# Keys' RMS factors as row scale of the exponentials, rope tables straight to place, four row buffers, gMLP layer norm folded, and own tiles 5 to 8 transposed between the query groups

## The chip, the cores and the metric

The kernel runs on the 8 cores of one Trainium2 chip. No core sends anything to another: each computes one eighth of the tokens from start to end and reads all inputs from HBM. The metric is the device time of the slowest core, in microseconds (us). Engines are named as in the profile: PE is TensorE's matrix multiply (PEld its weight load), DVE VectorE, ACT ScalarE, POOL GpSimd, SP SyncE, the engine that issues most transfers. POOL issues the transfers of weights and of x transposed.

## The reference

One encoder layer of width 2048 over 8192 tokens. The input is RMS-normalised and projected by one matrix to queries, keys and values (1024 columns each) and two gMLP halves. Cut to what matters:

```python
h = _rmsnorm(x, pre_mix_g); proj = h @ w_in           # q, k, v, gu, gv
q, k = rope(q), rope(k)                               # 16 maps of 64 each, cos and sin of the position
s = einsum(q, k) * 64 ** -0.5; p = softmax(s)         # over all 8192 keys
w = p[map 0] - lam * p[map 1]                         # a pair of maps for each of 8 heads
attn = _rmsnorm(w @ v, subln_g) * (1 - lambda_init)
vn = _layernorm(gelu(gv), gmlp_ln_g, gmlp_ln_b)
y = einsum('gpq,nqgc->npgc', w_s, vn) + b_s           # in blocks of 128 positions, 8 groups of 128 columns
gmlp = gelu(gu) * y
x = x + _rmsnorm(concat(attn, gmlp) @ w_out, post_mix_g)
x = x + _rmsnorm((silu(h2 @ w_gate) * (h2 @ w_up)) @ w_down, post_ffn_g)   # h2 = _rmsnorm(x, pre_ffn_g)
```

The RMS factor of a token, called r below, is a number for each row of x. It commutes with the projections, so the kernel multiplies x without it and applies r later.

## The kernel before

Each core owns 1024 tokens (8 tiles of 128) and needs keys and values of all 8192. The order of every engine is written out by hand, with waits on semaphores between them; nothing is scheduled by a planner.

**Start.** Rows of the own 8 tiles are loaded (`own_row`), cast to bf16 by DVE (`own_cast`, L875), squared and summed by ACT (`own_square`, L618), transposed by PE (`own_turn`, L272), and copied from PSUM half by ACT (`half_slices`, L626) and half by DVE (`odd_slices`, L883) into xc0 (tiles 0 to 3) and xc1 (tiles 4 to 7). Between tiles 3 and 4 stand the values (L291), keys (L299) and queries (L317) of the first 512 own tokens. ACT copies each raw group out (L605) and DVE turns it (`rope`, L916 to L926: a shuffle, two products with a table, a sum). `r_cols` (ACT, Ln and Exp) makes r from the sums, `r_parts` (DVE), `r_rows` (PE, L281) and `r_rows_out` (ACT) turn it into a row that is the same on all partitions.

**gMLP.** 16 gate groups follow (`gate_columns`, L339, 16 matmuls each), then for each of 8 tiles two groups of value columns (L350), and two tiles behind them the mixing over positions (`spatial`, 8 matmuls of 128x128, L362). ACT takes the GELU with its sum (L693) and the sum of squares (L698); DVE makes mean and variance (L1006 to L1009), ACT the reciprocal root (L700, L702), DVE then subtracts and scales (L1011), multiplies by the gain lnG (L1012) and adds lnB (L1013). The mixed tile is added to the bias bsb (L1019) and multiplied with the gate (L1023). lnG, lnB and bsb are rows broadcast to 128 partitions; SP issues them behind the stores of the second table half (`store_tables(1)`), and DVE's first layer norm waits for all three (`s_gc` 48, L1026). The second half of the queries (L317) ends this part.

**Attention.** 32 steps of 8 units each: 16 chunks of 512 keys for heads 0 to 3 (pass 1), again for heads 4 to 7 (pass 2). A unit is one head and 512 queries: PE makes scores (L378), ACT their exponentials (L709, two for each half unit), PE multiplies them with the values (L393), DVE adds the result to oacc (L1051). Between them PE makes keys and values of the next chunk from x transposed (L417, L420); ACT evicts them (L605, L611), DVE turns the keys. The rope tables of a chunk carry r of its keys: rows of x are loaded into two buffers (`load_row`), DVE sums squares (`row_ssq`, L906), ACT makes r, SP stores it (`store_r`) and loads it back broadcast with cosines and sines into `stage` (`load_stage`, 9 transfers), and POOL multiplies (`tables`, L1223, L1225) into tabr. POOL's weight loads of the second pass (wk's into `rows`, wq's) stand in step 13. The output projection and the FFN follow.

The own rows' conditions, on which the start rests:

```python
            if t >= 4:
                e.wait_ge(s_cast, t - 3 if t < 6 else t - 1)
                e.wait_ge(s_oq0, t - 3 if t < 6 else t - 1)
```

The functions that the change touches:

## Time and profile before

| | us |
|---|---|
| two runs | 3035.07, 3035.59; median 3035.33 |
| profiled execution, slowest core 7 | 3036.05, of which span 3034.5 |
| spans of the 8 cores | 3012.1 to 3034.5 |
| PE busy in the span | 2925.9 (96%) |
| DVE, ACT, POOL busy | 1331.2, 1392.6, 220.6 |
| exponentials (L709) | 1024 of 1023 ns, 991.2 in all |

PE is busy for 96% of the span. All of what it isn't lies before and in the gMLP part, at the ends of the passes and in the tail: the 40 slices of the profile show tenths of 5, 7, 9, 8 for PE at the start and 9 in all slices behind them but the last. The profiled execution is 0.7 us above the median.

### The profile page before, as it was taken

Reading aid. Unit: us, or ns where it says so; the run is one execution under the profiler, and the core shown is the slowest. Engines: PE = TensorE matmul, PEld = TensorE weight load, DVE = VectorE, ACT = ScalarE, POOL = GpSimd, SP = SyncE. Lnnn points to the kernel's source line nnn. Section 1 sums busy time; section 2 is a strip of 40 time slices with the busy share of each in tenths; the row PEclk is TensorE's granted clock in tenths of the full one; section 3 lists DMA queues with packets and bytes.
Section 4 is the critical chain, followed back from the end, with each engine's and each line's share of the span. In section 5 each row is a group of like instructions: output and inputs, shape, how many; then the busy total and the mean of one; then the engine's idle time right before and its main releaser. Section 6 shows DMA issues by size and latency. Waiting matters only on the chain.

```text
span 3034.5 us, 57265 instructions; the slowest of 8 cores (3012.1 to 3034.5 us)
## 1 busy us (share of the span) xinstructions
PE 2925.9 (96%) x20248; PEld 1457.5 (48%) x20248; DVE 1331.2 (44%) x2464; ACT 1392.6 (46%) x1805; POOL 220.6 (7%) x299
## 2 busy tenths in 40 slices
PE   5798999999999999999999999999999999999998
PEld 2344555555555545555555555544444444444443
DVE  5747555555555475434344343555103030212116
ACT  3355666666666656666666666743000000000013
POOL 1000000001010111001010100000000000000000
PEclk8799999999999999999999999999999999999999
DMA  9732575656575532433131322433853526263534
GB/s 190 180 91 84 132 141 133 150 118 142 126 140 107 106 77 48 93 72 77 40 73 44 66 51 42 99 126 125 151 86 60 94 39 114 42 111 56 97 98 167
DMA packets 68237, 302.49 MB, mean 100 GB/s; under 512 B 15232, under 2 KB 15360, under 8 KB 46976
## 3 DMA queue, kind: packets, MB, share of 16 engines
q0 software_dynamic: 29952, 161.76, 32.7%
q1 hardware_dynamic: 38016, 137.07, 13.5%
q8 instruction: 179, 2.93, 0.5%
q14 instruction: 90, 0.74, 0.1%
HBM read 438.49 MB, written 22.05 MB: 152 GB/s over the span
## 4 chain that ended last, share of the span: by engine, by line
PE 88%; DVE 4%; DMA 3%; issue 2%; ACT 2%; POOL 0%; SPq 0%; DVEq 0%; ACTq 0%; POOLq 0%
PE ps L553 20%; PE ps L393 16%; PE ps L420 14%; PE ps L417 14%; PE ps L572 10%; PE ps L378 9%; PE ps L512 2%; PE ps L517 2%; DMA rows<-x_rows 1%; PE ps L423 1%; DMA oacc<-pos 1%; DMA kvb<-bs 1%; PE ps L299 0%; DVE fin L906 0%; DMA sin_s<-kvb 0%
## 5 line engine op out<-in xcount | busy, mean ns | idle before, releaser
L709 ACT ACTIVATE eb<-ps 128x1024 bf16<-128x1024 f32 x1024 | 991.2, 1023 | 275.1 <-PE ps L378 274.8
L1051 DVE TENSOR_TENSOR oacc<-ps,oacc 128x387 f32<-128x387 f32 x720 | 326.6, 509 | 627.9 <-PE ps L393 627.9
L393 PEld LDWEIGHTS ps<-kvb,eb 128*128 128x128 bf16 x8192 | 467.2, 98 | 228.3 <-issue 226.3
L393 PE MATMUL ps<-kvb,eb 128*128 128x129 bf16 x8192 | 559.8, 221 | 11.2 <-DVE oacc L1051 6.9
L378 PE MATMUL ps<-qt,kvb 64*128 64x512 bf16 x2048 | 312.6, 382 | 10.9 <-ACT eb L709 10.4
L792 ACT ACTIVATE sgt<-ps 128x512 f32<-128x512 f32 x44 | 26.3, 597 | 496.8 <-PE ps L553 496.8
L417 PE MATMUL ps<-xc,rows 128*128 128x512 bf16 x1024 | 241.2, 379 | 0.0
L420 PE MATMUL ps<-wk,xc 128*128 128x512 bf16 x1024 | 241.2, 379 | 0.0
L417 PE MATMUL ps<-xc,wk 128*128 128x512 bf16 x960 | 229.0, 382 | 0.0
L420 PE MATMUL ps<-wv,xc 128*128 128x512 bf16 x960 | 226.8, 379 | 0.0
L378 PEld LDWEIGHTS ps<-qt,kvb 64*128 64x128 bf16 x2048 | 60.0, 94 | 227.3 <-issue 226.6
L605 ACT ACTIVATE krope<-ps 128x512 f32<-128x512 f32 x144 | 85.9, 597 | 163.4 <-PE ps L417 125.2
L611 ACT ACTIVATE kvb<-ps,sm 128x512 bf16<-128x512 f32 x128 | 87.7, 688 | 147.8 <-PE ps L420 131.6
L792 ACT ACTIVATE stage<-ps 128x512 f32<-128x512 f32 x44 | 26.3, 597 | 271.6 <-PE ps L553 271.6
L417 PEld LDWEIGHTS ps<-xc,rows 128*128 128x128 bf16 x1024 | 95.1, 98 | 91.5
L420 PEld LDWEIGHTS ps<-wk,xc 128*128 128x128 bf16 x1024 | 95.1, 98 | 91.5
L906 DVE SCALAR_TENSOR_TENSOR fin<-rows 128x2048 bf16<-128x2048 f32 x56 | 128.7, 2298 | 11.6 <-DMA rows<-x_rows 11.6
L417 PEld LDWEIGHTS ps<-xc,wk 128*128 128x128 bf16 x960 | 89.6, 99 | 88.1 <-issue 4.3
L572 PE MATMUL ps<-oacc,onb 128*128 128x512 bf16 x512 | 131.4, 379 | 0.0
L572 PE MATMUL ps<-oacc,xc 128*128 128x512 bf16 x512 | 131.4, 379 | 0.0
L420 PEld LDWEIGHTS ps<-wv,xc 128*128 128x128 bf16 x960 | 89.0, 98 | 84.9
L1197 POOL DMA_DIRECT2D xc<-x_t x120 | 65.5, 564 | 757.7 <-PE ps L420 755.6
(247 smaller groups left out, 3026.2 us busy)
## 6 DMA issues: line engine op xcount, KB each, us to landing
rows<-x_rows SPq DMA_DIRECT2D x62, 1024.0 KB, 9.2
xc<-x_t POOLq DMA_DIRECT2D x120, 512.0 KB, 12.3
oacc<-w_down POOLq DMA_DIRECT2D x8, 2048.0 KB, 24.3
tabr<-w_gu POOLq DMA_DIRECT2D x15, 1024.0 KB, 9.8
krope<-w_gu POOLq DMA_DIRECT2D x15, 1024.0 KB, 10.0
eb<-w_gu POOLq DMA_DIRECT2D x14, 1024.0 KB, 9.9
oacc<-x_rows SPq DMA_DIRECT2D x8, 1024.0 KB, 6.8
x_s<-oacc SPq DMA_DIRECT2D x8, 1024.0 KB, 5.4
```

The costliest lines, as they stand in the source:

```text
L378: ins = e.matmul(ps[:, 2 * i + m, :], KT_(s, h, m, 2 * half + i), qt[m * 64:(m + 1) * 64, s // 16 * 4 + h, qc * 512:(qc + 1) * 512], start ...
L393: ins = e.matmul(ps[:, b, c:c + 129], eb[:, B % 2, i, a * 128:(a + 1) * 128], vb[:, s % 2, 2 * half + i, h, 0:129], start=first and a % 3 ...
L417: ins = e.matmul(ps[:, 7, :], WK[p][:, k, i * 128:(i + 1) * 128], xbuf[n % 2][:, k, :], start=k == 0, stop=k == KC - 1)
L420: ins = e.matmul(ps[:, 7, :], xbuf[n % 2][:, k, i * 128:(i + 1) * 128], WV[p][:, k, :], start=k == 0, stop=k == KC - 1)
L553: ins = e.matmul(ps[:, 2 * w + v % 2, :], gup[c % 3][:, w, k, :], h2T(k)[:, tc * 512:(tc + 1) * 512], start=k == 0, stop=k == KC - 1)
L572: ins = e.matmul(ps[:, 4 + n, :], actT[g % 3][:, c, t * 128:(t + 1) * 128], wdp[g % 3][:, c, n * 512:(n + 1) * 512], start=g == gs[0] and ...
L605: e.activation(kraw[no % 2], ps[:, bank, :], AF.Copy).then_inc(s_pe, 1)
L611: e.activation(vb[:, n % 2, t, :, 0:128], ps[:, bank, :].rearrange("p (h d) -> p h d", d=128), AF.Copy, scale=rcol[:, c:c + 1]).then_inc(s ...
L709: e.activation(eb[:, B % 2, i, :], ps[:, 2 * i:2 * i + 2, :].rearrange("p a b -> p (a b)"), AF.Exp, scale=0.125).then_inc(s_ex, 1)
L906: e.scalar_tensor_tensor(sqjunk, rows[:, i % 2, :], 1.0, rows[:, i % 2, :], ALU.mult, ALU.mult, accum_out=ssq[:, i:i + 1]).then_inc(s_ssq, 1)
L1051: e.tensor_tensor(dst, ps[:, 4 + i, 0:w], dst, ALU.add).then_inc(s_oa, 1)
L1197: return e.dma_start(out=dst[:, 4 * j:4 * j + 4, :], in_=as_slot(src)[:, 4 * j:4 * j + 4, :])
```

## The change

- PE's order: the own tiles 4 and 5 (the fifth and sixth) are transposed between the query groups 1, 2 and 3 instead of behind all four. DVE's fourth key rope goes behind the casts of tiles 4 and 5, and its fourth query rope behind the gains of the gate weights. Row 6 is loaded into the upper half of qt right behind row 5; row 7 waits for cast and square of tile 4 alone.
- gMLP layer norm: one instruction subtracts and scales straight into bf16. The gain is applied behind the mixing, as a scalar for each partition, in eight operations of 128x128 that add the bias too; the bias of the norm goes through the mixing once (`spatial_bias`, 8 matmuls behind the value columns of tile 1) and is added to bsb. lnG is no longer broadcast, lnB is loaded by POOL's queue behind wsT. The statistics of a tile stand ahead of the output of the tile two before it.
- Keys: for chunks 2 to 15 in both passes the exponential's scale is rk = 0.125 r of the key's row (a column for each 128 keys) instead of the constant 0.125, and the tables are loaded by SP straight into tabr; `stage`, `store_r` and POOL's products for these chunks are gone. The tables of the own chunks are stored once (tab_s) and loaded again for chunks 16 and 17.
- Row buffers: four instead of two (the two of `rows`, the upper half of qt, onb). The sums of squares of chunk 2 leave the gate loop for step 0, those of chunk n stand in step n - 2.
- wq's load of the second pass stands in step 12; POOL's load of the second value weights no longer waits for the four sums of squares of chunk 2.

```diff
-    lnG, lnB = ebf[:, 0:2048].bitcast(F32), ebf[:, 2048:4096].bitcast(F32)
+    lnbw = kvb[:, 3072:4096]
...
-            rows[:, 0, :], rows[:, 1, :], rows[:, 0, :], rows[:, 1, :]]
+            rows[:, 0, :], rows[:, 1, :], flat(qt)[:, 4096:8192].bitcast(F32), rows[:, 0, :]]
+    rowb = [rows[:, 0, :], rows[:, 1, :], flat(qt)[:, 4096:8192].bitcast(F32), onf]
...
+        def spatial_bias():
+            e.wait_ge(s_ws, 32)
+            e.wait_ge(s_pe, 6)
+            for g in range(8):
+                ins = e.matmul(ps[:, 4 + g // 4, (g % 4) * 128:(g % 4 + 1) * 128], lnbw[:, g * 128:(g + 1) * 128],
+                               wsT[:, g * 128:(g + 1) * 128], start=True, stop=True)
+            ins.then_inc(s_gmm, 1)
...
-                e.wait_ge(s_ws, 16)
-                e.wait_ge(s_pe, 6)
+                e.wait_ge(s_bias, 1)
...
-        for h in range(4):
-            start_queries(0, h)
-        for t in range(4, 8):
-            own_turn(t)
+        start_queries(0, 0)
+        start_queries(0, 1)
+        own_turn(4)
+        start_queries(0, 2)
+        own_turn(5)
+        start_queries(0, 3)
+        own_turn(6)
+        own_turn(7)
         r_rows(1)
...
             value_columns(t, 0)
             value_columns(t, 1)
+            if t == 1:
+                spatial_bias()
...
+            if n >= 2:
+                e.wait_ge(s_r, n + 1)
+                e.activation(rk[:, 4 * n:4 * n + 4], rcol[:, 4 * n:4 * n + 4], AF.Copy, scale=0.125).then_inc(s_rk, 1)
...
         evict_raw("Q", 0, 0, 0)
+        evict_raw("Q", 0, 1, 1)
         half_slices(4)
-        evict_raw("Q", 0, 1, 1)
         own_square(6)
         half_slices(5)
         evict_raw("Q", 0, 2, 2)
-        own_square(7)
         half_slices(6)
         evict_raw("Q", 0, 3, 3)
+        own_square(7)
         half_slices(7)
...
-        r_cols(2)
...
-                e.wait_ge(s_gmm, t - 1)
+                e.wait_ge(s_gmm, t)
...
+            n = B // 16 % 16
+            if B % 16 == 0 and 2 <= B // 16 < 16:
+                e.wait_ge(s_rk, n - 1)
             for i in range(2):
+                c = 4 * n + 2 * (B % 2) + i
                 e.wait_ge(s_sc, 2 * B + i + 1)
...
                 e.activation(eb[:, B % 2, i, :], ps[:, 2 * i:2 * i + 2, :].rearrange("p a b -> p (a b)"), AF.Exp,
-                             scale=0.125).then_inc(s_ex, 1)
+                             scale=0.125 if n < 2 else rk[:, c:c + 1]).then_inc(s_ex, 1)
         def o_rstd(F):
...
-        e.wait_ge(s_vln, NT)
...
-                if u == 1 and 3 <= s + 2 < 16:
-                    r_cols(s + 2)
+                if u == 1 and 2 <= s + 1 < 16:
+                    r_cols(s + 1)
...
-            e.wait_ge(s_row[i % 2], 16 * (i // 2 - 3))
+            e.wait_ge(s_row[t], 16 * (n - 1))
...
+            if n + qc < 2:
+                e.wait_ge(s_tb, n + qc + 1)
+            else:
+                e.wait_ge(s_tl[tb], tab_value(n + qc))
...
-            rope("K", 0, j)
+            if j < 3:
+                rope("K", 0, j)
         own_cast(4)
         own_cast(5)
+        rope("K", 0, 3)
...
-        rope("Q", 0, 3)
         odd_slices(7)
         r_parts(1)
         for k in range(KC):
             gain(slotA, k, s_gw[0], 16, s_gwg[0])
+        rope("Q", 0, 3)
...
-            if G < 4:
-                row_ssq(2, G)
...
-        def gmlp_ln(t):
-            gv = gvt[t % 2]
+        def gmlp_stats(t):
             mean, var = lnmean[:, t:t + 1], lnvar[:, t:t + 1]
             e.wait_ge(s_lsq, t + 1)
...
             e.scalar_tensor_tensor(var, lnsq[:, t:t + 1], 1.0 / 1024, var, ALU.mult, ALU.subtract).then_inc(s_lvar, 1)
+        def gmlp_norm(t):
             e.wait_ge(s_lrs, t + 1)
-            e.wait_ge(s_lc, lc.up(e.tensor_scalar(gv, gv, mean, var, ALU.subtract, ALU.mult)))
-            e.wait_ge(s_lc, lc.up(e.tensor_tensor(gv, gv, lnG, ALU.mult)))
-            e.tensor_tensor(vlnb[t % 2], gv, lnB, ALU.add).then_inc(s_vln, 1)
+            e.tensor_scalar(vlnb[t % 2], gvt[t % 2], lnmean[:, t:t + 1], lnvar[:, t:t + 1], ALU.subtract,
+                            ALU.mult).then_inc(s_vln, 1)
         def gmlp_out(t):
...
-            e.tensor_tensor(ytmp, ps[:, 4:6, :].rearrange("p a b -> p (a b)"), bsb, ALU.add).then_inc(s_yt, 1)
+            for g in range(8):
+                c = slice(g * 128, (g + 1) * 128)
+                ins = e.scalar_tensor_tensor(ytmp[:, c], ps[:, 4 + g // 4, (g % 4) * 128:(g % 4 + 1) * 128], lngc[:, g:g + 1],
+                                             bsb[:, c], ALU.mult, ALU.add)
+            ins.then_inc(s_yt, 1)
...
-        e.wait_ge(s_gc, 48)
         e.wait_ge(s_gu, 16)
         for t in range(NT):
+            if t == 2:
+                e.wait_ge(s_gc, 16)
+                e.wait_ge(s_gmm, 1)
+                e.tensor_tensor(bsb, ps[:, 4:6, :].rearrange("p a b -> p (a b)"), bsb, ALU.add).then_inc(s_bias, 1)
+            gmlp_stats(t)
+            if t == 2:
+                e.wait_ge(s_bias, 1)
             if t >= 2:
                 gmlp_out(t - 2)
-            gmlp_ln(t)
+            gmlp_norm(t)
...
-                if s <= 12 and u >= 4:
-                    row_ssq(s + 3, u - 4)
+                if s <= 13 and u >= 4:
+                    row_ssq(s + 2, u - 4)
...
+            e.wait_ge(s_osin, 2)
+            e.wait_ge(s_rbe, n + 1)
+            c = slice(n * 512, (n + 1) * 512)
+            e.tensor_tensor(tabr[:, n, 0, :], own_cos[:, c], rown[n], ALU.mult)
+            e.tensor_tensor(tabr[:, n, 1, :], own_sin[:, c], rown[n], ALU.mult).then_inc(s_tb, 1)
         tables(0)
         e.wait_ge(s_tst[0], 12 * 16)
         slot(slotB, win_d[7]).then_inc(s_gw[1], 16)
...
-        e.wait_ge(s_ssq, 4)
+        e.wait_ge(s_cast, 8)
+        e.wait_ge(s_oq0, 8)
         slot(rows_w, win_d[9]).then_inc(s_gw[3], 16)
         e.wait_ge(s_gm, 8)
         slot(slotA, win_d[8]).then_inc(s_gw[2], 16)
         e.wait_ge(s_tst[1], 12 * 16)
         e.dma_start(out=wsT, in_=wsT_d).then_inc(s_ws, 16)
+        e.dma_start(out=lnbw, in_=row(lnb_d)).then_inc(s_ws, 16)
...
+            if s == 12:
+                for j in range(4):
+                    piece(wq, win_d[1], j).then_inc(s_wq[j], 16)
             if s == 13:
                 e.wait_ge(s_ssq, 56)
                 for j in range(4):
                     piece(rows_w, win_d[3], j).then_inc(s_wk[j], 16)
...
-                    piece(wq, win_d[1], j).then_inc(s_wq[j], 16)
...
+                e.wait_ge(s_cast, t - 3 if t < 7 else 5)
+                e.wait_ge(s_oq0, t - 3 if t < 7 else 5)
+            e.dma_start(out=xrow[t], in_=xrow_d[t * 128:(t + 1) * 128, :]).then_inc(s_own[t % 4], 16)
...
         def load_row(n, t):
+            if n == 2 and t < 2:
+                e.wait_ge(s_gm, 32)
+            elif n == 2:
+                e.wait_ge(s_cbs, 32)
+            else:
+                e.wait_ge(s_ssq, 4 * (n - 3) + t + 1)
             i = 4 * n + t
...
-            e.dma_start(out=rows[:, i % 2, :], in_=xrow_d[i * 128:(i + 1) * 128, :]).then_inc(s_row[i % 2], 16)
...
+            e.dma_start(out=rowb[t], in_=xrow_d[i * 128:(i + 1) * 128, :]).then_inc(s_row[t], 16)
+        def load_table(n):
+            b, c = n % 2, slice(n % 16 * 512, (n % 16 + 1) * 512)
             if n == 2:
...
+            elif n == 18:
+                e.wait_ge(s_rp, rope_no("Q", 16, 3) + 1)
+            else:
+                e.wait_ge(s_rp, rope_no("K", n - 2, 3) + 1)
...
+            if n in (16, 17):
+                e.dma_start(out=tabr[:, b].rearrange("p a t -> p (a t)"), in_=tab_s[b]).then_inc(s_tl[b], 16)
+            else:
+                for m in range(2):
+                    for q in range(2):
+                        part, freq = slice(m * 64 + q * 32, m * 64 + q * 32 + 32), slice(q * 16, q * 16 + 16)
...
         own_row(5)
+        own_row(6)
         store_tables(0, tabA)
-        own_row(6)
         own_row(7)
...
         store_tables(1, tabB)
         e.wait_ge(s_tst[1], 12 * 16)
-        e.dma_start(out=lnG, in_=row(lng_d)).then_inc(s_gc, 16)
-        e.dma_start(out=lnB, in_=row(lnb_d)).then_inc(s_gc, 16)
         e.dma_start(out=bsb, in_=row(bs_d)).then_inc(s_gc, 16)
-        store_r(0)
-        store_r(1)
...
+        e.wait_ge(s_tb, 2)
+        for b in range(2):
+            e.dma_start(out=tab_s[b], in_=tabr[:, b].rearrange("p a t -> p (a t)")).then_inc(s_ts, 16)
+        load_table(2)
+        load_row(2, 0)
+        load_row(2, 1)
...
+        load_row(2, 2)
+        load_row(2, 3)
+        for n in range(3, 16):
+            load_table(n)
+            for t in range(4):
+                load_row(n, t)
         for n in range(16, NSTEP):
-            load_stage(n)
+            load_table(n)
```

On PE around the own tiles (eb is the cast tile, identb the identity, xc the transposed x, wq the query weights); before:

```order
6 L317 MATMUL ps<-xc,wq 128x512 x64
7 L272 MATMUL ps<-identb,eb 128x128 x64
8 L281 MATMUL ps<-identb,stage 128x128 x12
9 L339 MATMUL ps<-xc,oacc 128x512 x256
```

and now:

```order
6 L325 MATMUL ps<-xc,wq 128x512 x32
7 L280 MATMUL ps<-identb,eb 128x128 x16
8 L325 MATMUL ps<-xc,wq 128x512 x16
9 L280 MATMUL ps<-identb,eb 128x128 x16
10 L325 MATMUL ps<-xc,wq 128x512 x16
11 L280 MATMUL ps<-identb,eb 128x128 x32
12 L289 MATMUL ps<-identb,stage 128x128 x12
13 L347 MATMUL ps<-xc,oacc 128x512 x256
```

Two of the four transposes of 16 now stand ahead of the last two query groups; the gates (L339, now L347) follow the same rows as before.

On DVE for one tile of the layer norm (sm holds the small columns, kvb the bias row, eb the broadcast gain and bias); before:

```order
137 L1006 TENSOR_REDUCE sm<-sm 128x1
138 L1007 TENSOR_SCALAR sm<-sm 128x1
139 L1008 TENSOR_TENSOR sm<-sm 128x1
140 L1009 SCALAR_TENSOR_TENSOR sm<-sm 128x1
141 L1011 TENSOR_SCALAR oacc<-oacc,sm 128x1024
142 L1012 TENSOR_TENSOR oacc<-oacc,eb 128x1024
143 L1013 TENSOR_TENSOR oacc<-oacc,eb 128x1024
144 L1019 TENSOR_TENSOR oacc<-ps,kvb 128x1024
145 L1023 TENSOR_TENSOR qt<-oacc,qt 128x4x128
146 L1023 TENSOR_TENSOR onb<-oacc,onb 128x4x128
```

and now:

```order
144 L1036 TENSOR_REDUCE sm<-sm 128x1
145 L1037 TENSOR_SCALAR sm<-sm 128x1
146 L1038 TENSOR_TENSOR sm<-sm 128x1
147 L1039 SCALAR_TENSOR_TENSOR sm<-sm 128x1
148 L1052 SCALAR_TENSOR_TENSOR oacc<-ps,sm,kvb 128x128 x8
149 L1058 TENSOR_TENSOR qt<-oacc,qt 128x4x128
150 L1058 TENSOR_TENSOR onb<-oacc,onb 128x4x128
151 L1043 TENSOR_SCALAR oacc<-oacc,sm 128x1024
```

Two passes of 128x1024 are gone, one has become eight of 128x128, and the output of the tile two before stands between the statistics and the norm.

## Rows read from the trace of the kernel before

**Rows 1.** Span and mean granted clock of single cores.

```profile
core 1: 3033.2 us, clock 0.990
core 7: 3034.5 us, clock 0.985
```

**Rows 2.** Core 7 by stretch: length, busy time by engine, granted clock, DMA share, GB/s.

```profile
core 7: us, PE busy (x) PEld busy (x) DVE busy (x) ACT busy (x) POOL busy (x), PEclk, DMA share, GB/s
72.00:117.30 45.30, 24.80 (x141) 12.77 (x138) 33.88 (x75) 17.88 (x24) 0.66 (x2) 0.70 0.92 237
117.30:174.40 57.10, 57.07 (x257) 25.58 (x258) 42.36 (x88) 15.77 (x20) 5.96 (x5) 0.97 0.61 138
174.40:267.60 93.20, 78.16 (x387) 35.93 (x385) 53.82 (x92) 50.20 (x88) 0.00 (x0) 0.95 0.16 51
267.60:1060.00 792.40, 786.46 (x6689) 412.75 (x6689) 449.75 (x793) 533.86 (x625) 75.33 (x99) 1.00 0.61 129
```

**Rows 3.** Timeline of PE ahead of the gates: start, duration, line, idle before.

```profile
82.66 13.43 PE L317 MATMUL ps<-xc,wq 128*128 128x512 bf16 x52 [1.80 <-DVE wq L897]
102.42 1.01 PE L272 MATMUL ps<-identb,eb 128*128 128x128 bf16 x8 [0.19 <-DVE xc L883]
117.33 4.97 PE L339 MATMUL ps<-xc,oacc 128*128 128x512 bf16 x14 [0.95 <-DVE oacc L897]
```

**Rows 4.** Timeline of ACT, squares of own tiles and the last half slice.

```profile
86.12 1.91 ACT L618 ACTIVATE fin<-rows 128x2048 bf16<-128x2048 f32 x1 [1.95 <-DMA rows<-x_rows]
...
105.98 1.91 ACT L618 ACTIVATE fin<-rows 128x2048 bf16<-128x2048 f32 x1 [4.42 <-DMA rows<-x_rows]
...
110.15 1.02 ACT L626 ACTIVATE xc<-ps 128x1024 bf16<-128x1024 bf16 x1 [0.77 <-PE ps L272]
```

**Rows 5.** Timeline of DVE: a cast, the start of a rope, the next copy.

```profile
97.84 1.22 DVE L875 CAST eb<-rows 128x2048 bf16<-128x2048 f32 x1
...
98.98 0.72 DVE L916 STREAM_SHUFFLE krope<-krope 128x512 f32<-128x512 f32 x1
...
101.59 0.68 DVE L883 COPY xc<-ps 128x1024 bf16<-128x1024 bf16 x1
```

**Rows 6.** Timeline of SP: rows 6 and 7; the second tables' first store.

```profile
87.19 1.49 SPq L1325 DMA_DIRECT2D rows<-x_rows  x2
...
156.57 0.33 SPq L1338 DMA_DIRECT2D cos_s<-eb  x1
```

**Rows 7.** Groups of PE and timeline of PE in the layer norm part.

```profile
L362 PE MATMUL ps<-kvb,oacc 128*128 128x128 bf16 x64 | 5.7, 240 | 15.0 <-DVE oacc L1019 10.8 <-DVE oacc L1013 4.2
...
174.37 3.62 PE L350 MATMUL ps<-oacc,xc 128*128 128x512 bf16 x16
177.82 3.62 PE L350 MATMUL ps<-rows,xc 128*128 128x512 bf16 x16
...
243.12 0.61 PE L362 MATMUL ps<-kvb,oacc 128*128 128x128 bf16 x8 [1.42 <-DVE oacc L1019]
243.57 3.62 PE L317 MATMUL ps<-xc,wq 128*128 128x512 bf16 x16
```

**Rows 8.** Timeline of DVE: the first layer norm, a gain product.

```profile
192.63 0.15 DVE L1006 TENSOR_REDUCE sm<-sm 128x1 f32<-128x2 f32 x1 [16.64 <-DMA kvb<-bs]
...
203.57 1.23 DVE L1012 TENSOR_TENSOR oacc<-oacc,eb 128x1024 f32<-128x1024 f32 x1
```

**Rows 9.** Groups: small operations of DVE, mean ns in front of the second bar.

```profile
L1070 DVE SCALAR_TENSOR_TENSOR fin<-fin 128x128 f32<-128x128 f32 x64 | 18.9, 352 | 1.7
```

**Rows 10.** DMA issues: queue, count, KB, median us to landing.

```profile
kvb<-bs SPq DMA_DIRECT2D x1, 512.0 KB, 18.2
kvb<-wsT POOLq DMA_DIRECT2D x1, 256.0 KB, 11.7
```

**Rows 11.** Timeline and waits of PE in the attention.

```profile
905.76 2.06 PE L393 MATMUL ps<-kvb,eb 128*128 128x129 bf16 x16 [2.43 <-DVE oacc L1051]
...
PE ps L378 <- ACT eb L709: 10.4, 14, 2.0
```

**Rows 12.** ACT's exponentials, and one operation with constant scale (L650) and a column's (L652).

```profile
L709 ACT ACTIVATE eb<-ps 128x1024 bf16<-128x1024 f32 x1024 | 991.2, 1023 | 275.1 <-PE ps L378 274.8
...
L650 ACT ACTIVATE onb<-oacc,sm x1: 1149/1149/1149, 33.4 to 33.4; 128x1024 f32<-128x1024 f32 x1
...
L652 ACT ACTIVATE onb<-oacc,sm x1: 1242/1242/1242, 37.7 to 37.7; 128x1024 f32<-128x1024 f32 x1
```

More of the change, by code:

```diff
@@ L61, in rope_no, with tab_value @@
     return 84 + 4 * (n - 17) + i
+def tab_value(n):
+    return 16 * sum(1 if m in (16, 17) else 8 for m in range(2 + n % 2, n + 1, 2))
 class Count:
@@ L1286, in _ @@
             if s in (15, 31):
-                for u in range(2 if s == 15 else 0, 8):
+                for u in range(8):
                     map1(s // 16 * 8 + u, s * 8 + u)
```

114 lines of the change are left out of this document (31 added, 83 removed).

## The prediction

> **What bounds the kernel now.** I read the spans of the cores first: the slowest is core 7 with 3034.5 us, core 1 is 1.3 us behind it [rows 1], so what follows is worked out for core 7 and holds for the time if the others move alike. Then the table by stretch [rows 2]. The reader should see two kinds of stretch in it. In the gates, 117.3 to 174.4, PE is busy for 57.07 of 57.10 us, and in the first attention pass for 786.46 of 792.40: nothing that other engines do there can pay unless PE waits for it. Ahead of the gates PE is busy for 24.8 of 45.3 us at a granted clock of 0.70, and in the layer norm part for 78.16 of 93.20. The gain must come from these two stretches and from the few single waits of the attention.
>
> **The own tiles.** PE ends the first query groups at 82.66 + 13.43 = 96.1 and turns tiles until the gates start at 117.33; one half tile takes 1.01 us [rows 3]. What it waits for is row 7, which SP issues together with row 6 at 87.19 [rows 6] and which lands at 105.98, 18.8 us later; ACT had then been idle 4.42 us for it [rows 4]. From the landing to the gates 11.35 us go by.
>
> The fourth key rope moves behind the two casts. A rope is 101.59 - 98.98 = 2.6 us of DVE, a cast 98.98 - 97.84 = 1.15, a copy 0.6 to 0.7 [rows 5]. So the cast of tile 4, for which the load of row 7 waits, ends 2.6 us earlier and SP issues at 84.6. Row 6 now leaves right behind row 5 and doesn't share this moment. Row 6's cast ran at 97.84 without a wait, so the first row of the old pair took at most 97.84 - 87.19 = 10.65 us, the second 18.8. These are the two ends for a row that is alone: landing at 95.2 to 103.4; I take 96, near the first, because half of the bytes of that moment are gone.
>
> With the row there, DVE sets the pace from the landing of row 5, 86.12 [rows 4]: three casts (1.15 each), four ropes (the fourth key's and three queries', since the fourth query rope goes behind the gains; 2.6 each), and copies of three tiles (0.65 each) make 3.5 + 10.4 + 2.0 = 15.8, so 101.9. PE's own work ends earlier: 96.1 for the queries and, with about 1 us for a tile in the midst of them, some 3.5 of turning, so 99.7. From the start of ACT's last half slice to the gates it took 117.33 - 110.15 = 7.2 us before [rows 3, 4] (the slice, a table load, r, its parts, PE's broadcast, the copy out), and this stays: 109.1. I add 0.4 for a wait between DVE and PE and take **109.5**, 7.8 earlier. If the row lands at 103.4, a cast, a turn (1.0) and the 7.2 follow: 112.8. The fourth query rope (2.6 us of DVE) now stands beside the gates, where DVE is busy for 42.4 of 57.1 us and also loses four sums of squares, so it is hidden; were it not, the second gate group would wait for at most these 2.6.
>
> **The gates.** 57.1 us before and after, since PE has no gap there [rows 2].
>
> **The layer norm.** A group of value columns or queries takes 177.82 - 174.37 = 3.45 us, a mixing 243.57 - 243.12 = 0.45 [rows 7]. Without waits the part is 16 x 3.45 + 4 x 3.45 + 8 x 0.45 = 72.6; it takes 93.2. The waits in front of the mixing are 15.0 of the rest, 10.8 for the output add (L1019) and 4.2 for the norm [rows 7]; the last 5.6 is work behind waits at the lower clock, for the granted clock is 0.95 here against 1.00 later [rows 2]. Where they come from: DVE starts the first norm at 192.63 after 16.64 us of idling, when the bias row lands [rows 8], and then needs, tile for tile, more than PE: 4 statistics (about 1.0), 0.9, 1.23, 1.23, 1.22 and 1.3 us and a wait of 2 us for the reciprocal root.
>
> The change takes the two products of 1.23 us out of each tile [rows 8], and puts the output of the older tile where DVE waited for ACT. The add becomes eight operations of 128x128. The nearest row has 352 ns for one from SBUF [rows 9], 2.8 us for eight against 1.22 for one pass. So DVE has 1.0 + 2.8 + 1.3 + 0.9 = 6.0 us for a tile, ACT 50.20 / 8 = 6.3 [rows 2], PE 7.35: PE becomes the bound. The Trainium skill ("VectorE: DVE Perf Modes", section "The TRN2 errata") speaks against such small tiles: each instruction pays a fixed cost, and its cycle table gives about 0.26 us for 128 elements from PSUM; by it the eight would be an estimated 2.1 us, and the part comes out the same, since both are below PE's 7.35.
>
> The sum is then 72.6 + 0.45 for the mixing of the norm's bias = 73.05, plus what I leave of the waits: 1.5 us ahead of tile 6's mixing (only one query group stands between the last norm and it) and 1.3 at the lower clock behind it: **76** instead of 93.2. With none of these it is 73; with twice as much, 79.
>
> It needs the constants. PE wants wsT and the norm's bias 57.1 + 13.8 = 70.9 us behind the start of the gates, DVE the other bias about then. Before, the first store of the second tables was issued at 156.57, 39.2 behind the start of the gates [rows 6], held up by DVE, which had four sums of squares of 2.3 us between the angles; these are gone, so the stores leave up to 5 us earlier, and the constants, behind them, at some 51. A broadcast of 512 KB took 18.2 us beside two others, wsT 11.7 [rows 10]; with one broadcast fewer I take 11.7 to 18.2 again: landing at 63 to 69, a cover of 2 to 8 us.
>
> **The attention.** It takes 3034.5 - 267.6 = 2766.9 us [rows 1, 2]. Its largest single wait is 2.43 us at 905.76 [rows 11]: DVE's add is late since DVE stood waiting for a row of x; PE then runs about 1.9 us at the lower clock. Four row buffers, and sums one step later, take that away: -4.3. The waits for exponentials are 10.4 in 14 [rows 11]; those of step 15 lie at weight loads that now come a step earlier, perhaps -3.
>
> Against it, the scale by a column makes an exponential longer. The rows have 1149 ns with a constant and 1242 with a column [rows 12]: 0.093 us more for 128x1024. For 14 chunks, 2 passes, 32 exponentials each: 896 x 0.093 = 83 us more of ACT. It is hidden: in the first pass ACT is idle for 792.4 - 533.9 = 258.5 us [rows 2]. A unit has 6.55 us of PE (792.4 over 121 units) and 4.77 of ACT, which becomes 5.14. I leave +1 to 2 for it and for the additional Copy of r in each step. POOL's products and SP's stores go and were waited for by nobody. Rest: **2761**; bounds 2757 (both gains and 3 more) and 2767 (nothing).
>
> **Sum.** 109.5 + 57.2 + 76 + 2761 = 3003.7 of span; 1.5 us lie around the span in the profiled execution (3036.05), so 3005.2. The median of the runs is 0.7 below that execution; I state **3005**. A verdict needs 2%, 61 us: the change is far from that.
>
> **Rivals.**
>
> Forecast as above: 2998 to 3010, chance 0.62. The ends are the layer norm at 73 and the rest at 2757 (-7), and the row late with the norm at 79 (+6).
>
> Tiles turned in a slower order: PE has waits between short groups there, and the clock of 0.70 in this stretch [rows 2] shows that it is already at 1.2 GHz for much of it. If the last two query groups run at the lower level, they cost 6.9 more and each half tile 1.01 instead of half of it: 96.1 + 6.9 + 7 x 1.01 + 7.2 = 117.3, so nothing is left of the 7.8 and the time is 3013. For it: the groups now wait for each other; against it: 32 matmuls stand between the turns. The Trainium skill ("TensorE: Matmul & The Clock Gate", section "HAM oscillation — how this bites in real kernels") says that waits between groups of matmuls send the clock down again; by that rule this is the likely case. With a late row 7 it gives 3009 to 3013; chance 0.13.
>
> Constants late: if the two broadcasts take the 18.2 us or more behind stores that come no earlier (39.2 + 16 + 18.2 = 73.4), PE waits 3 us at the bias mixing and runs some 2 at the lower clock: 3008 to 3012. For it: the norm's bias lies third in line behind wsT; against: one transfer fewer. The skill ("DMA: Bandwidth & Descriptors", section "Issuing engines are not separate DMA queues") says that another issuing engine gives no other DMA engines; by it the move to POOL's queue gains nothing here. Chance 0.12.
>
> Better than thought: no wait in the layer norm (73), row 7 early and PE's bound (107), rest 2757: 2994 to 2998. Chance 0.07.
>
> The gain is given back, or the change does not do what it says: PE ahead of the scores is 25 us earlier, but the transfers of x and rows then collide with table loads straight to place that each key rope waits for, and every chunk's first score waits. 31 such loads, 0.5 to 1 us each, take back 15 to 30 us: 3020 to 3035. Before, the tables had a stage ahead of them; now a table can be loaded only when the chunk two before it has been turned, which is still a step (52 us) ahead. Chance 0.04.
>
> Slower: the column scale makes ACT the bound. It decides from (6.55 - 4.77) / 4 = 0.45 us more for an exponential; the row has 0.093. If it were 0.55 more, a unit would be 4.77 + 2.2 = 6.97, 0.42 above PE's, and 224 units make +94: 3099. Nothing in the rows speaks for a price five times that of [rows 12], but these are other functions than Exp and read SBUF, not PSUM. Chance 0.02.
>
> **How the numbers follow.** The likeliest case gives the time, 3005. The range must leave out no more than 2 in 10; from 2995 it takes in most of the better case, and up to 3018 both middle rivals: 2995 to 3018. Faster by over 2% (below 2975) needs twice the gain of any case: 0.01. Slower by over 2%: 0.02. Within: 0.97.
>
> **What would show it.** The gates start near 109.5 and row 7 lands before 100; the first scores follow 133 us later, with less than 5 us of waits before the mixings; the constants land before PE asks for them. An exponential has about 1.115 us and PE's wait for them stays near 10 us. No wait of over 2 us stands at step 12. If the exponentials are at 1.4 us or longer, or key ropes wait for tables, I am wrong in kind; if the gates start after 113, in the order of the own tiles.

## The result, and the profile after

The changed kernel takes 3004.56 us (median; 3003.88 to 3005.72) against 3035.59 us (3032.83 to 3038.6); the ratio is 0.9897, with a 95% interval of 0.9884 to 0.9911. It is 1.0% faster, clear of the uncertainty and far from 2%. (Both kernels have disturbed runs, up to several hundred us longer and with cores at a lower granted clock; such runs are left out of every number here.) The profiled execution took 3003.88 us, of which 3002.3 span.

Spans and granted clocks after, of four cores:

```profile
core 0: 2999.1 us, clock 0.993
...
core 2: 3002.3 us, clock 0.990
...
core 4: 2998.5 us, clock 0.994
...
core 7: 2998.9 us, clock 0.994
```

The spans of all 8 now lie within 3.8 us; before they lay within 22.4. (In other executions it is 2.7 to 6.0 now and 15.5 to 34.2 before, and which core is the slowest changes.) Core 7 gained 35.6 us, core 0 13.0 and core 2 only 10.7. So the change did not make eight equal cores faster by 30 us: each gained about 11 at least, and the slow ones also lost what only they had paid. Cut at the first gate, the first value column and the first scores of each core, and averaged over the 8 cores (us, range in brackets):

| | start to gates | gates | norm part | attention and rest |
|---|---|---|---|---|
| before | 113.5 (109.7 to 119.8) | 56.9 | 89.4 (84.2 to 96.0) | 2762.3 (2757.3 to 2768.3) |
| after | 107.2 (105.6 to 108.4) | 57.2 | 75.2 (75.2 to 75.3) | 2760.3 (2759.5 to 2761.2) |

Core 7 after, by stretch, with the columns of [rows 2]:

```profile
72.00:107.10 35.10, 22.40 (x137) 11.46 (x137) 29.71 (x67) 17.30 (x22) 0.69 (x2) 0.80 0.90 226
107.10:163.80 56.70, 56.70 (x256) 25.45 (x257) 38.04 (x86) 16.43 (x21) 6.52 (x6) 0.97 0.61 132
163.80:239.00 75.20, 73.48 (x393) 35.11 (x391) 42.95 (x128) 47.04 (x83) 0.00 (x0) 1.00 0.12 42
239.00:1031.40 792.40, 788.33 (x6720) 414.35 (x6720) 456.34 (x812) 576.90 (x644) 38.31 (x73) 1.00 0.56 133
```

In the norm part PE's idle time fell from 15.0 to 1.7 us and the granted clock rose from 0.95 to 1.00, the upper level throughout. Ahead of the gates the clock is 0.80, not 0.70. Timeline of PE and DVE there (core 7), against [rows 3, 5]:

```profile
92.11 1.06 PE L280 MATMUL ps<-identb,eb 128*128 128x128 bf16 x16
93.00 3.62 PE L325 MATMUL ps<-xc,wq 128*128 128x512 bf16 x16
96.45 1.06 PE L280 MATMUL ps<-identb,eb 128*128 128x128 bf16 x16
98.33 0.61 PE L280 MATMUL ps<-identb,eb 128*128 128x128 bf16 x8 [0.82 <-ACT xc L651]
100.51 0.61 PE L280 MATMUL ps<-identb,eb 128*128 128x128 bf16 x8 [1.57 <-DVE xc L911]
104.71 1.44 PE L289 MATMUL ps<-identb,stage 128*128 128x128 bf16 x12 [3.60 <-DVE stage L920]
107.09 5.08 PE L347 MATMUL ps<-xc,oacc 128*128 128x512 bf16 x16 [0.94 <-DVE oacc L925]
...
84.37 1.23 DVE L903 CAST eb<-rows 128x2048 bf16<-128x2048 f32 x1 [1.80 <-DMA rows<-x_rows]
...
95.93 1.22 DVE L903 CAST eb<-rows 128x2048 bf16<-128x2048 f32 x1
```

A whole tile of 16 transposes takes 1.06 us between query groups, where a half took 1.01 [rows 3]. The cast of tile 7 (95.93) waits for nothing; its row was issued at 82.70 and had landed at 95.6. What PE waits for now is r of the second 512 tokens: 3.60 + 0.94 us. The 16 matmuls of the first gate group behind these waits take 5.08 us; 16 of a query group take 3.62. Groups and issues after, with the columns of [rows 9, 10, 12]:

```profile
L1052 DVE SCALAR_TENSOR_TENSOR oacc<-ps,sm,kvb 128x128 f32<-128x128 f32 x64 | 17.3, 344 | 0.1
L378 PE MATMUL ps<-kvb,oacc 128*128 128x128 bf16 x64 | 4.9, 219 | 1.7 <-DVE oacc L1052 1.6
L738 ACT ACTIVATE eb<-ps,sm 128x1024 bf16<-128x1024 f32 x896 | 947.9, 1112 | 189.3 <-PE ps L394 189.3
L738 ACT ACTIVATE eb<-ps 128x1024 bf16<-128x1024 f32 x128 | 123.8, 1023 | 33.5 <-PE ps L394 33.5
...
kvb<-bs SPq DMA_DIRECT2D x1, 512.0 KB, 5.6
kvb<-lnb POOLq DMA_DIRECT2D x1, 256.0 KB, 10.9
```

### The profile page after: what moved, and what is told of

The parts are those of the page before. It is cut to its first block, busy times and chain, and to the rows that moved or that the text cites. A ratio compares the mean times of both kernels' runs of the same rounds, so it can differ in the third digit from the quotient of the medians.

```text
span 3002.3 us, 56693 instructions; the slowest of 8 cores (2998.5 to 3002.3 us)
## 1 busy us (share of the span) xinstructions
PE 2897.0 (96%) x19890; PEld 1456.4 (49%) x20256; DVE 1314.2 (44%) x2505; ACT 1473.3 (49%) x1817; POOL 142.0 (5%) x240
## 4 chain that ended last, share of the span: by engine, by line
PE 94%; issue 2%; DVE 2%; DMA 1%; ACT 1%; POOL 0%; SPq 0%; DVEq 0%; ACTq 0%; POOLq 0%
PE ps L575 20%; PE ps L409 17%; PE ps L436 14%; PE ps L433 14%; PE ps L594 10%; PE ps L394 9%; PE ps L347 2%; PE ps L539 2%; PE ps L358 2%; PE ps L534 2%; PE ps L439 1%; DMA oacc<-pos 1%; PE ps L325 1%; PE ps L307 0%; DMA sm<-cols 0%
## 5 line engine op out<-in xcount | busy, mean ns | idle before, releaser
L738 ACT ACTIVATE eb<-ps,sm 128x1024 bf16<-128x1024 f32 x896 | 947.8, 1111 | 189.2 <-PE ps L394 189.2
L394 PE MATMUL ps<-qt,kvb 64*128 64x512 bf16 x2048 | 315.0, 382 | 14.8 <-ACT eb L738 13.4
L436 PE MATMUL ps<-wk,xc 128*128 128x512 bf16 x962 | 228.0, 379 | 3.3
L433 PE MATMUL ps<-xc,rows 128*128 128x512 bf16 x961 | 227.8, 379 | 3.3
L436 PE MATMUL ps<-wv,xc 128*128 128x512 bf16 x900 | 213.8, 379 | 3.2
L433 PE MATMUL ps<-xc,wk 128*128 128x512 bf16 x900 | 213.8, 379 | 3.2
L738 ACT ACTIVATE eb<-ps 128x1024 bf16<-128x1024 f32 x128 | 123.8, 1022 | 33.5 <-PE ps L394 33.5
```

The costliest lines, as they stand in the source:

```text
L394: ins = e.matmul(ps[:, 2 * i + m, :], KT_(s, h, m, 2 * half + i), qt[m * 64:(m + 1) * 64, s // 16 * 4 + h, qc * 512:(qc + 1) * 512], start ...
L433: ins = e.matmul(ps[:, 7, :], WK[p][:, k, i * 128:(i + 1) * 128], xbuf[n % 2][:, k, :], start=k == 0, stop=k == KC - 1)
L436: ins = e.matmul(ps[:, 7, :], xbuf[n % 2][:, k, i * 128:(i + 1) * 128], WV[p][:, k, :], start=k == 0, stop=k == KC - 1)
L738: e.activation(eb[:, B % 2, i, :], ps[:, 2 * i:2 * i + 2, :].rearrange("p a b -> p (a b)"), AF.Exp, scale=0.125 if n < 2 else rk[:, c:c + ...
```

## The experiments

The first eight start from the changed kernel; the last two improve on it. Stages are means over the 8 cores of one profiled execution each, cut as above.

**Own tiles and rows as before.** Core of the edit on PE (DVE, ACT and the rows' loads follow):

```diff
-        start_queries(0, 0)
-        start_queries(0, 1)
-        own_turn(4)
...
+        for h in range(4):
+            start_queries(0, h)
+        for t in range(4, 8):
+            own_turn(t)
```

> The kernel after the change, with the own tiles as before: four query groups, then four tiles turned; rows 6 and 7 loaded as a pair behind the casts of tiles 4 and 5; key rope 3 ahead of the casts, query rope 3 ahead of the last copy. My theory (the late pair of rows and DVE's order cost the 8 to 9 us ahead of the gates): the gates start at 115 to 118 instead of 105.6 to 108.4, everything behind moves with them, time 3012 to 3014. Rival (the start is earlier because other loads of this time have gone): gates stay at 106 to 109 and the time at 3005.

It took 3012.78 us, in a single run. The gates start at 113.2 on average (109.0 to 119.0), the other stages don't move (57.3, 75.2, 2760.5). I had 115 to 118 for the start; the spread of the old start is back. The second row of the pair took 8.3 to 20.4 us to land, and the two cores with the longest landings, 20.4 and 18.4, start their gates last, at 119.0 and 116.7.

**Only the loads of rows 6 and 7 as before:**

```diff
-                e.wait_ge(s_cast, t - 3 if t < 7 else 5)
+                e.wait_ge(s_cast, t - 3 if t < 6 else t - 1)
...
-        own_row(6)
         store_tables(0, tabA)
+        own_row(6)
```

> The kernel after the change with rows 6 and 7 loaded as before (row 6 behind the table stores and the cast of tile 4, row 7 behind the cast of tile 5), the turning order left as changed. My theory (the lateness of row 7 sets the gates' start on the cores where it lands late, DVE's order on the others): row 7 lands 15 to 19 us behind 85 to 87, that is at 101 to 106, and the gates start 9.4 us behind it, 110 to 115; mean 112 against 113.2 with the old turning order and 107.2 as changed. Rival (DVE's order alone counts): 107 to 108.

It took 3005.4 and 3011.7 us; the second is the profiled one. The gates start at 109.1 on average: on seven cores at 106.7 to 109.6, on core 6 at 115.7. On that core SP was late and issued both rows together, and DVE stood waiting for the second (SP, then DVE's cast of tile 7):

```profile
87.16 0.35 SPq L1355 DMA_DIRECT2D qt<-x_rows  x1
87.66 0.35 SPq L1355 DMA_DIRECT2D rows<-x_rows  x1
...
105.81 1.23 DVE L903 CAST eb<-rows 128x2048 bf16<-128x2048 f32 x1 [6.57 <-DMA rows<-x_rows]
```

My 112 was too late: on the other seven cores row 7 was issued by itself at 85.7 to 88.0 and had landed by 94.7 to 98.9. So of the 6.0 us that the start gains on average, 4.1 are the order of turns and ropes, 1.9 the rows. Where a pair does land late, it is the rows that decide, and the time is the slowest core's; in the run of 3005.4 us no core was held up so (the longest span is 3003.9).

**The layer norm as before** (two products, one add, three broadcasts, waits for all):

```diff
-            e.tensor_scalar(vlnb[t % 2], gvt[t % 2], lnmean[:, t:t + 1], lnvar[:, t:t + 1], ALU.subtract,
-                            ALU.mult).then_inc(s_vln, 1)
+            e.wait_ge(s_lc, lc.up(e.tensor_scalar(gv, gv, lnmean[:, t:t + 1], lnvar[:, t:t + 1], ALU.subtract, ALU.mult)))
+            e.wait_ge(s_lc, lc.up(e.tensor_tensor(gv, gv, lnG, ALU.mult)))
+            e.tensor_tensor(vlnb[t % 2], gv, lnB, ALU.add).then_inc(s_vln, 1)
...
+        e.wait_ge(s_gc, 48)
         e.wait_ge(s_gu, 16)
```

> The kernel after the change, with the layer norm as before: gain and bias as broadcast rows in two products of 1.23 us for each tile, one add of 1.22 us for the output, DVE's first norm waits for three broadcasts. My theory (about half of the 18 us were the products, the other half the constants' lateness, and the constants now come earlier since the table stores leave earlier): the part from the first value column to the first scores takes 86 to 90 us instead of 75.2, time 3016 to 3020. Rival 1 (all 18 us belong to the norm's own form): 92 to 94 us, 3022 to 3024. Rival 2 (all was lateness): 76 to 79 us, 3005 to 3009.

3012.51 us (3011.77 to 3016.73). The part takes 84.2 us on every core, below the 86 to 90 that I had. DVE's first norm waits for ACT's sum of squares, not for a broadcast:

```profile
173.03 0.16 DVE L1028 TENSOR_REDUCE sm<-sm 128x1 f32<-128x2 f32 x1 [7.67 <-ACT oacc L713]
```

84.2 is also what the best core had before. So the form of the norm costs 9.0 us on all cores, and what is left of the old part, 0 to 12 us by core (5.2 on average), I put down to the lateness of the constants. On core 7 of this kernel the three broadcasts were issued from 158.75 on and took 5.1, 7.4 and 10.5 us; before they were issued from 172.96 on, and the last took 18.2 [rows 10]. That they leave earlier because DVE's four sums of squares are gone from between the angles is argued; no run puts these back.

**Only the two products back**, on data that lie in place:

```diff
-            e.tensor_scalar(vlnb[t % 2], gvt[t % 2], lnmean[:, t:t + 1], lnvar[:, t:t + 1], ALU.subtract,
-                            ALU.mult).then_inc(s_vln, 1)
...
+            e.wait_ge(s_lc, lc.up(e.tensor_tensor(gv, gv, ebf[:, 0:2048].bitcast(F32), ALU.mult)))
+            e.tensor_tensor(vlnb[t % 2], gv, ebf[:, 2048:4096].bitcast(F32), ALU.add).then_inc(s_vln, 1)
```

> The kernel after the change with the two passes of 128x1024 put back into each norm of a tile, on data that lie in place already (the second tables instead of gain and bias, so the mixed values are not the reference's); nothing waits for a broadcast. My theory (DVE then needs 6.0 + 2.5 = 8.5 us for a tile against PE's 7.35, so DVE is the bound): the part takes 84 us instead of 75.2, time 3014. Rival (the passes were hidden and only the wait for the constants counted): 76 us, 3005.

3012.7 us (3010.69 to 3013.4); the part takes 82.2 us, on all cores 82.0 to 82.6. The passes of 1.23 us are worth 7.0 of the 9.0 us; the other 2.0 are left for the order of statistics and outputs and the single add, which no run tells apart. I had 84; that the first and last tiles don't pay is my reading.

**A constant scale for all exponentials:**

```diff
-                             scale=0.125 if n < 2 else rk[:, c:c + 1]).then_inc(s_ex, 1)
+                             scale=0.125).then_inc(s_ex, 1)
```

> The kernel after the change with the constant 0.125 as scale of all exponentials (keys of chunks 2 to 15 then lack their RMS factor). My theory (a column costs 0.089 us for an exponential, and PE waits for it only in step 31, which has no projections between the scores): 32 x 0.089 = 2.8 us less, 3002. Rival 1 (hidden everywhere): 3005. Rival 2 (paid everywhere): 896 x 0.089 = 80 us less, 2925.

3001.28 to 3004.3 us, median 3001.96: 2.6 us less, about as expected, though the runs of the two kernels overlap. The steps tell it more surely, and it is not in step 31. Cut further, at PE's first and last query projection of the second pass, its last projection of keys or values and its first output projection (us, means over the cores):

| | first scores to step 15 | step 15 | steps 16 to 30 | step 31 | behind it |
|---|---|---|---|---|---|
| before | 801.1 (797.3 to 805.7) | 80.3 | 788.5 | 44.4 | 1048.1 |
| after | 800.1 (800.1 to 800.2) | 79.7 | 786.4 | 45.5 | 1048.6 |
| constant scale | 798.0 | 80.0 | 786.4 | 45.3 | 1049.7 |

**The constant in step 31 alone:**

```diff
-                             scale=0.125 if n < 2 else rk[:, c:c + 1]).then_inc(s_ex, 1)
+                             scale=0.125 if n < 2 or B // 16 == 31 else rk[:, c:c + 1]).then_inc(s_ex, 1)
```

> The kernel after the change with the constant 0.125 as scale in step 31 alone (the keys of the last chunk of pass 2 then lack their RMS factor there). My theory (the column's 0.089 us is paid in step 31, where PE has no projections between the scores, 32 x 0.089 = 2.8 us, and hidden elsewhere): the rest behind the first scores falls from 2760 to 2758 us on every core, as with the constant everywhere, time 3002 to 3003. Rival (it is paid in small parts over the 28 steps): the rest stays at 2760.

3002.48 to 3005.49 us; first scores to step 15 800.4, step 31 45.0, all from the first scores on 2759.8. My theory falls: step 31 gives at most 0.5. Since steps 16 to 30 take 786.4 with either scale, the column costs nothing there. In pass 1 the step itself tells, measured from one making of r to the next on ACT (the value that most steps have): **52.43 us before, 52.74 after, 52.55 with the constant scale**; in steps 16 to 30 786.4 / 15 = 52.43. Only pass 1 makes r of the next keys. Timeline of ACT after, in the unit that does it:

```profile
307.37 0.60 ACT L630 ACTIVATE krope<-ps 128x512 f32<-128x512 f32 x1 [1.01 <-PE ps L433]
307.86 0.29 ACT L618 ACTIVATE sm<-sm 128x4 f32<-128x4 f32 x1
308.24 0.21 ACT L620 ACTIVATE sm<-sm 128x4 f32<-128x4 f32 x1
308.54 0.21 ACT L623 ACTIVATE sm<-sm 128x4 f32<-128x4 f32 x1
308.68 1.94 ACT L738 ACTIVATE eb<-ps 128x1024 bf16<-128x1024 f32 x2
```

Three small operations, 0.8 us in all, stand between an eviction and the exponentials that PE wants next. With two of them and the short exponential PE didn't notice; with the Copy added a step is 0.12 longer, with the longer exponential as well 0.31. This is tested by the last experiment.

**Two row buffers instead of four:**

```diff
-    rowb = [rows[:, 0, :], rows[:, 1, :], flat(qt)[:, 4096:8192].bitcast(F32), onf]
+    rowb = [rows[:, 0, :], rows[:, 1, :], rows[:, 0, :], rows[:, 1, :]]
```

> The kernel after the change with two row buffers instead of four, each row loaded when the sum two before it is done. My theory (a late row makes DVE late and costs some cores one or two waits of PE with a lower clock behind it): some cores lose 2 to 7 us and the cores differ by 3 to 8 us again, time 3006 to 3011. Rival (the sums' earlier place is what helps, the buffers do nothing): 3005 and a spread of 4 us as in the kernel after the change.

3003.72 and 3004.13 us; first scores to step 15 800.1 on every core. The rival holds: the buffers do nothing for the time. What did take the irregular steps away (one step of 56.77 us on core 7 before, with the wait of [rows 11]) no run shows. The trace of before has a candidate (SP, then DVE):

```profile
864.78 0.38 SPq L1355 DMA_DIRECT2D r_s<-sm  x1
883.36 0.62 SPq L1370 DMA_DIRECT2D stage<-cos_s  x1
...
889.51 19.52 SPq L1351 DMA_DIRECT2D rows<-x_rows  x4
...
902.65 2.49 DVE L906 SCALAR_TENSOR_TENSOR fin<-rows 128x2048 bf16<-128x2048 f32 x1 [6.59 <-DMA rows<-x_rows]
```

SP stored r at 864.78 and waited for that store, which took 18.5 us to land, before it issued the nine loads of `stage` (6.2 us of issues) and only then the row for which DVE waited. In the changed kernel no row stands behind such a store. That this was the cause is argued, not shown.

**Small copies ahead of each exponential.** One, three and six copies of a column:

```diff
+                e.wait_ge(s_lsq, 8 + 6 * (2 * B + i))
+                for j in range(6):
+                    e.activation(smc(500 + j), hpi, AF.Copy).then_inc(s_lsq, 1)
                 e.activation(eb[:, B % 2, i, :], ps[:, 2 * i:2 * i + 2, :].rearrange("p a b -> p (a b)"), AF.Exp,
```

> As the kernel with three copies, with one copy (0.2 us more for an exponential). My theory: below the point of 0.36, so hidden in all steps with projections; paid in step 31 (32 x 0.2 = 6.4 us) and at the bursts of step 15 (1 to 2): 3011 to 3013. Rival (ACT is already close to the bound): 3030 or more.

> The kernel after the change with three copies of one column on ACT ahead of every exponential, each 0.2 us by the nearest row, so 0.6 more for an exponential. The slower rival's point of decision: a unit of ACT is 4 x 1.111 + 0.64 = 5.09 us against 6.55 of PE, so it decides at 0.36 us more for an exponential. My theory: a unit becomes 5.09 + 2.4 = 7.5, 0.95 over PE's, for about 240 units 225 us, and 32 x 0.6 = 19 in step 31: 3250. Rival (ACT's waits overlap and the point lies higher): below 3100. Rival (PE's clock falls in the gaps too): above 3300.

> The kernel after the change with six copies of one column ahead of every exponential. Three of them moved the exponential by 0.28 us in the trace, not 0.6, so that kernel stayed below the point of 0.36. Six are 0.57. My theory (the point is where ACT's unit passes PE's): a unit is 5.09 + 2.28 = 7.37 us against 6.55, 0.82 for some 240 units, 200 us, and 18 in step 31: 3220. Rival (the point doesn't exist, ACT's work spreads over unit borders): below 3100.

3008.66, 3039.22 and 3176.74 us. Steps 16 to 30 take 786.5, 796.9 and 860.9 us, against 786.4. My 3250 for three and 3220 for six were too high. The 4 us that one copy costs lie ahead of step 15 (803.3) and in it (81.0); step 31, where I had put 6.4, takes 45.2. Core 3 with six copies:

```profile
600.57 0.66 ACT L740 ACTIVATE sm<-sm 128x1 f32<-128x1 f32 x6
601.13 1.10 ACT L741 ACTIVATE eb<-ps,sm 128x1024 bf16<-128x1024 f32 x1
602.18 0.67 ACT L740 ACTIVATE sm<-sm 128x1 f32<-128x1 f32 x6
602.76 1.09 ACT L741 ACTIVATE eb<-ps,sm 128x1024 bf16<-128x1024 f32 x1
```

Six copies of 192 ns each push the exponential back by 0.56 us, not 1.15; three by 0.28, one by 0.09. With six a unit takes 860.9 / 120 = 7.17 us; with three 6.64, with one 6.55. So there is no sharp point at 0.36: PE already pays 0.09 us a unit at 0.28, where ACT is still busy for only 88% of the time (1250 to 1700 us, core 7; with six copies 96%). The price begins between 0.09 and 0.28 us an exponential, and at 0.56 it is 172 us.

**The gates don't wait for r; the gains of step 15 are spread:**

```diff
-        r_rows(1)
         for G in range(16):
             gate_columns(G)
+            if G == 1:
+                r_rows(1)
...
-        rope("Q", 0, 2)
         odd_slices(6)
+        for k in range(KC):
+            gain(slotA, k, s_gw[0], 16, s_gwg[0])
         odd_slices(7)
         r_parts(1)
+        rope("Q", 0, 2)
         rope("Q", 0, 3)
...
-                    if u in (1, 2):
-                        for k in range(8 * (u - 1), 8 * u):
+                    if u < 4:
+                        for k in range(4 * u, 4 * u + 4):
```

> The kernel after the change with two edits. First: the gate groups don't wait for r of the second 512 tokens: its broadcast goes behind the second gate group into another bank, DVE scales the gate weights ahead of the last copy, and query ropes 2 and 3 go behind it. Second: the 16 gains on ACT in step 15 are spread, 4 in each of units 0 to 3, instead of 8 in each of units 1 and 2. My theory: gates start at 100 to 101 instead of 105.6 to 108.4 (7 us), and PE's 4.8 us of waits in step 15 go, with the clock that falls behind them (2 us): 3005 - 14 = 2991. Rival (the gates' early start is taken back because the constants or DVE's evictions come late): 2997 to 2999. Rival (neither): 3005.

2988.68 us (2988.36 to 2990.69), against the 2991 expected; ratio to before 0.9847 (0.9832 to 0.9863). The gates start at 99.4 on average instead of 107.2, step 15 takes 75.0 us instead of 79.7. The two edits act in different stages, so each can be read by itself. The waits in step 15 were for eight gains in a row on ACT, twice (`wk` is the name of the tile that holds the weights). In the changed kernel (core 2), ACT and then PE:

```profile
1055.49 5.00 ACT L778 ACTIVATE wk<-wk,sm 128x512 bf16<-128x512 bf16 x8
1060.39 2.09 ACT L738 ACTIVATE eb<-ps,sm 128x1024 bf16<-128x1024 f32 x2
...
1061.63 0.39 PE L394 MATMUL ps<-qt,kvb 64*128 64x512 bf16 x2 [1.78 <-ACT eb L738]
1062.63 0.61 PE L394 MATMUL ps<-qt,kvb 64*128 64x512 bf16 x2 [0.61 <-ACT eb L738]
```

**And r of the next keys in three pieces:**

```diff
-                if u == 1 and 2 <= s + 1 < 16:
-                    r_cols(s + 1)
+                if 1 <= u <= 3 and 2 <= s + 1 < 16:
+                    r_cols(s + 1, (u - 1,))
```

> The kernel with both edits (gates without waiting for r, gains of step 15 spread), and a third: the three operations on ACT that make r of the next chunk's keys stand one each in units 1, 2 and 3 of a step instead of all three in unit 1. In pass 1 a step takes 52.74 us as changed, 52.55 with the constant scale and 52.43 before the change; in steps 16 to 30, which make no r, it takes 52.43 with a column's scale as well. My theory (the burst of r behind a key eviction, 0.8 us with the Copy, together with longer exponentials, makes PE wait once a step): with the burst spread a step of pass 1 takes 52.43 to 52.5, 13 to 14 steps give 3 to 4 us, time 2985. Rival (the sums of squares on DVE or the loads of rows cost it): steps stay at 52.7 and the time at 2989.

2985.5 us (2984.56 to 2986.4); ratio to before 0.9824 (0.9806 to 0.9842). A step of pass 1 takes 52.43 us again, first scores to step 15 795.8 instead of 800.1 in the changed kernel and 801.0 in the one just above. The sums of squares and the loads of rows stayed where they were, so the burst of r was the cause. One third of it now:

```profile
305.74 0.60 ACT L632 ACTIVATE krope<-ps 128x512 f32<-128x512 f32 x1 [1.01 <-PE ps L432]
306.24 0.20 ACT L622 ACTIVATE sm<-sm 128x4 f32<-128x4 f32 x1
306.33 1.93 ACT L740 ACTIVATE eb<-ps 128x1024 bf16<-128x1024 f32 x2
```

This version is 19 us below the changed kernel and 51 to 53 below the one before.

## Why the prediction was right, and where it wasn't

The time came out as forecast, 3005, and the stages that were to gain did gain for the reasons given. That it fits to 1 us is in part luck. The sum of 3003.7 was for core 7, and core 7 took 107.1 + 56.7 + 75.2 + 2759.9 = 2998.9, 4.8 less; the time was set by core 2, with 3002.3, which the sum never spoke of.

- **Start to gates.** 107.1 on core 7 against 109.5, for the reason given. The row left at 82.70 (84.6 foreseen), took 12.9 us (at most 10.65 foreseen for an early one) and so landed at 95.6 (96): two misses that cancel. Row 5 landed at 84.4, 1.8 earlier than in [rows 4], and the last slice to the gates took 6.6 instead of 7.2. DVE's order was the bound, as said.
- **The turning order at a lower clock** (rival) didn't happen: the clock was 1.00 up to 100 us, and a whole tile took 1.06 us. PE did not wait between the query groups; the two waits of 0.82 and 1.57 us in the last tiles left the transposes at the same pace. The Trainium skill ("TensorE: Matmul & The Clock Gate", section "HAM oscillation — how this bites in real kernels") tells of groups of matmuls that each wait for a load and then start at the lower clock; with no wait between the groups, that case did not arise here. Where PE waited for longer, 3.60 us ahead of r's broadcast and 0.94 behind it, this trace agrees: the clock was 0.50 from 104.7 to 110.0, and the first gate group took 5.08 us instead of 3.62.
- **Norm part.** 75.2 against 76. The one wait that was left is 1.65 (1.5 foreseen), ahead of tile 6's mixing, as foreseen; the 1.3 for a lower clock behind it did not come. The small operations are 344 ns against 352 from the row, but this closeness is chance: the row is a mean in which a few operations took 1.2 to 1.3 us (see the attention below) and most 0.29. The estimate by the Trainium skill's table ("VectorE: DVE Perf Modes", section "The TRN2 errata"), 0.26 us, is too low in this trace.
- **The constants.** Issued 48.8 behind the gates' start (51 foreseen). The last of them, the norm's bias on POOL's queue, landed 60.6 behind it, not 63 to 69; DVE's bias took 5.6 us, wsT 9.0, the norm's bias 10.9. The 18.2 came from a moment with three broadcasts in flight.
- **The attention: right in the sum, wrong in the parts.** 2759.9 against 2761. The late row was sized well enough (its step fell from 56.77 to 52.74), but "four row buffers" were not what removed it. "Perhaps -3" in step 15 failed: the waits there were put down to weight loads, and they are ACT's own gains; they stayed (80.3 to 79.7). "+1 to 2" for the scale and the Copy was really 0.31 x 13 = 4.0; the price of an exponential was right (0.089 against 0.093) and the cover of 258 us idle time was real, but a burst of 0.8 us at one place in the step isn't covered by idle time elsewhere. PE's wait for exponentials rose from 10.4 to 13.4 us, where it was to stay near 10. These misses cancel.
- **"POOL's products ... were waited for by nobody"** was wrong too, and it hid a gain. Steps 16 to 30 became 2.1 us shorter on every core, and all of it lies in step 16, which fell from 56.23 to 54.15. Before (core 7: DVE, POOL, then PE) and after:

```profile
1155.57 1.22 DVE L1070 SCALAR_TENSOR_TENSOR fin<-fin 128x128 f32<-128x128 f32 x1
1156.93 1.34 DVE L1070 SCALAR_TENSOR_TENSOR fin<-fin 128x128 f32<-128x128 f32 x1
1156.79 1.33 POOL L1223 TENSOR_TENSOR tabr<-stage 128x512 f32<-128x512 f32 x1
1158.26 1.36 POOL L1225 TENSOR_TENSOR tabr<-stage 128x512 f32<-128x512 f32 x1
1162.18 1.72 PE L393 MATMUL ps<-kvb,eb 128*128 128x129 bf16 x16 [1.35 <-DVE oacc L1049]
...
1110.15 0.29 DVE L1111 SCALAR_TENSOR_TENSOR fin<-fin 128x128 f32<-128x128 f32 x1
```

Around POOL's two table products, single DVE operations that otherwise take 0.28 us took 1.22 and 1.34, DVE's copy came late, PE waited 1.35 us and then took 1.72 us for 16 products with the values instead of 1.08. On all eight cores the second unit of step 16 took 8.6 us, and takes 6.55 now. In step 0 the second unit took 8.2 to 8.3 us on seven cores (on core 0 with DVE operations of 2.13 and 1.57 us instead of 0.7 beside the same two products); now it takes 6.55. These 3.8 us a core nearly make up for the 4.0 above. No run puts POOL's products back, so that they held DVE up is read from the times, not shown by experiment.

- **The premise that the others move alike** failed. The prediction was worked out for core 7 and said so, but the other cores gained 10.7 to 31.3 us. Worked out for core 0, with a norm part of 84.2 and a start of 111.9, these two would have come to a gain of little over 10 us.
- **Slower rival.** Its 4.77 us of ACT for a unit is not what [rows 2] give: 533.9 / 121 = 4.41. And the point that it places at 0.45 us more is not sharp, as the copies show. Six copies and the column together are 0.65 us more for an exponential; by its way of counting that is 4.77 + 2.6 - 6.55 = 0.82 us for each of 224 units, 184 us. A unit lost 0.62, and the kernel 172.
